# A kernel of two transformer blocks: attention computed by pairs of heads, with transposed outputs and the group norm applied after the output product

### What is the reference?

```python
p = softmax(s)                      # swa: with a sink logit as one more column
o_a, o_b, o_c = ...                 # na 256 wide, mla 384 wide, swa 384 wide
o = jnp.concatenate([rms_norm(o_a, gn[:A_W]),
                     rms_norm(o_b, gn[A_W:A_W + B_W]),
                     rms_norm(o_c, gn[A_W + B_W:])], axis=-1)
h = h + o @ w_out[l]
h = h + expert_choice_ffn(rms_norm(h, ffn_norm[l]), ...)
# block one: mix = concatenate([attn_out, u * (W_s layer_norm(vs) + b)]) @ w_out
```

### What does the change do?

Attention now goes by pairs of heads. Scores of the two heads are products over rows 0 to 63 and 64 to 127 (for mla both over 96 rows); the padded copies are gone. Turned probabilities of two query tiles are kept side by side; the values (64 columns) are the weights, and 256 columns of probabilities stream past, the two heads writing the two halves of PSUM's partitions, so the output comes transposed. The inverse sums are spread over 64 columns, turned on TensorE, copied by ScalarE and multiplied in by VectorE. The outputs of the second block go to xT directly; GpSimd squares and gains them, products with a column of ones sum the squares, and w_out is applied by groups, whose factor 1/rms goes in as VectorE adds each result to h (24 additions of 128x512 in place of 8). The four bias tables of "na" are loaded behind the last mla pair and prepared by GpSimd; the gated unit's layer norm goes from VectorE to GpSimd.

```diff
+            def attention(pairs, sg, l=0):
+
+                units = [(n, kind, i, t) for n, (kind, i) in enumerate(pairs) for t in range(T)]
+                for s in range(len(units) + 3):
+                    if s < len(units):
+                        n, kind, i, t = units[s]
+                        k0, k1 = first_key(kind, t) * P, end_key(kind, t) * P
+                        if s >= 2:
+                            pe.wait_ge(sg["prob"].sem, sg["prob"].at(2 * s - 2, l))
+                        for j in range(2):
+                            pe.matmul(bank[2 * (s % 2) + j][:, 0:k1 - k0], queries(kind, i, j)[:, t * P:(t + 1) * P],
+                                      keys(kind, i, j)[:, k0:k1], start=True, stop=True).then_inc(sg["score"].sem, 1)
+                    if 1 <= s <= len(units):
+                        u = s - 1
                         n, kind, i, t = units[u]
...
+                        for j in range(2):
+                            pe.wait_ge(sg["prob"].sem, sg["prob"].at(2 * u + j + 1, l))
+                            if u >= 1:
+                                copied = sg["pt_a" if j else "pt_v"]
+                                pe.wait_ge(copied.sem, copied.at(u, l))
+                            for c in range(end_key(kind, t) - first_key(kind, t)):
+                                mm = pe.transpose(bank[4 + j][:, c * P:(c + 1) * P], prob[u % 2][j][:, c * P:(c + 1) * P],
+                                                  ident)
+                            mm.then_inc(sg["turned"].sem, 1)
+                    if s >= 5 and s % T == 1:
+                        inverses(sg, s // T - 1, rb1 if pairs is PAIRS1 else rb2, l)
+                    if s >= 3:
+                        m, second = divmod(s - 3, 2)
+                        n, kind, i, _ = units[2 * m]
+                        tp = m % 2
+                        chunks = both_tiles(kind, tp)
+                        if not second:
+                            pe.wait_ge(sg["pt_v"].sem, sg["pt_v"].at(2 * m + 2, l))
+                            pe.wait_ge(sg["pt_a"].sem, sg["pt_a"].at(2 * m + 2, l))
+                            if tp == 0 and n >= 1:
+                                pe.wait_ge(sg["inverse_ok"].sem, sg["inverse_ok"].at(n, l))
+                        h0 = (len(chunks) + 1) // 2
+                        for x in range(h0, len(chunks)) if second else range(h0):
+                            c, ts = chunks[x]
+                            for j in range(2):
+                                o = split(bank[6 + n % 2][HD * j:HD * j + HD, :], t=T)[:, ts[0]:ts[-1] + 1, :]
+                                pt = turned_probs(kind, m, j)[:, c, ts[0] - 2 * tp:ts[-1] + 1 - 2 * tp, :]
+                                mm = pe.matmul(o, values(kind, i, j, c), pt, start=(x == 0), stop=(x == len(chunks) - 1))
+                        if second:
+                            mm.then_inc(sg["pv"].sem, 1)
+
+            def inverses(sg, n, rb, l):
+
+                pe.wait_ge(sg["inverse"].sem, sg["inverse"].at(n + 1, l))
+                if n >= 1:
+                    pe.wait_ge(sg["head_out"].sem, sg["head_out"].at(n, l))
+                for t in range(T):
+                    mm = pe.transpose(bank[6 + (n + 1) % 2][:, t * P:(t + 1) * P], rb[:, t * P:(t + 1) * P], ident)
+                mm.then_inc(sg["inverse_mm"].sem, 1)
...
-                for n in range(2 * T):
-                    t, half = divmod(n, 2)
-                    pairs = [(oT2[:, k, t * P:(t + 1) * P], slot[4 + half][:, k, :]) for k in range(K)]
-                    (product(bank[n][:, :], pairs) if n else
-                     first_product(bank[n][:, :], pairs, gnm["a"], gnm["v"], l)).then_inc(wo2_mm.sem, 1)
-                pe.wait_ge(h2_sum.sem, h2_sum.at(2 * T, l))
+                for g, ks in enumerate(GROUPS2):
+                    pe.wait_ge(gained.sem, gained.at((3, 6, 8)[g], l))
+                    for y in range(2 * T):
+                        n = 2 * T * g + y
+                        t, half = divmod(y, 2)
+                        if n == 4:
+                            pe.wait_ge(att2["inverse_ok"].sem, att2["inverse_ok"].at(len(PAIRS2), l))
+                        if n == 5:
+                            pe.wait_ge(att2["head_out"].sem, att2["head_out"].at(len(PAIRS2), l))
+                        if n >= 6:
+                            pe.wait_ge(h2_sum.sem, h2_sum.at(n - 5, l))
+                        product(bank[WO2[n % 6]][:, :], [(xT[:, k, t * P:(t + 1) * P], slot[4 + half][:, k, :])
+                                                         for k in ks]).then_inc(wo2_mm.sem, 1)
+                    if g == 0:
+                        pe.wait_ge(squared.sem, squared.at(3, l))
+                        sums(2, bank[5][:, 0:T]).then_inc(ss_mm.sem, 1)
+                pe.wait_ge(h2_sum.sem, h2_sum.at(6 * T, l))
...
+                def exps(s, j):
+
+                    n, kind, i, t = units[s]
+                    w, at = (end_key(kind, t) - first_key(kind, t)) * P, column(n, j, t)
+                    p = prob[s % 2][j][:, 0:w]
+                    act.wait_ge(sg["shifted"].sem, sg["shifted"].at(2 * s + j + 1, l))
+                    if kind == "mla":
+                        if s >= 2:
+                            act.wait_ge(sg["turned"].sem, sg["turned"].at(2 * (s - 2) + j + 1, l))
+                        act.activation(p, bank[2 * (s % 2) + j][:, 0:w], ACT.Exp, bias=negmax[:, at:at + 1],
+                                       accum_out=total[:, at:at + 1]).then_inc(sg["prob"].sem, 1)
+                    else:
+                        act.activation(p, p, ACT.Exp, bias=negmax[:, at:at + 1], scale=-1.0,
+                                       accum_out=total[:, at:at + 1]).then_inc(sg["prob"].sem, 1)
+
+                for s in range(len(units) + 3):
+                    if pairs is PAIRS1 and s == GATE_STD:
                         act.wait_ge(g1_var.sem, T)
                         act.activation(std[:, 0:T], mv[:, 1:8:2], ACT.Sqrt, bias=eps_ln).then_inc(g1_std.sem, 1)
...
+                    if s >= 6 and s % T == 2:
+                        n = s // T - 1
+                        act.wait_ge(sg["inverse_mm"].sem, sg["inverse_mm"].at(n + 1, l))
+                        if n >= 1:
+                            act.wait_ge(sg["head_out"].sem, sg["head_out"].at(n, l))
+                        act.activation(r1 if pairs is PAIRS1 else r2, bank[6 + (n + 1) % 2][:, :], ACT.Copy)\
+                           .then_inc(sg["inverse_ok"].sem, 1)
+                    if s < len(units):
+                        exps(s, 0)
+                    if 1 <= s <= len(units):
+                        u = s - 1
                         n, kind, i, t = units[u]
...
+                        act.wait_ge(sg["turned"].sem, sg["turned"].at(2 * u + 2, l))
+                        if u >= 4:
+                            act.wait_ge(sg["pv"].sem, sg["pv"].at(u // 2 - 1, l))
+                        k0, k1 = first_key(kind, t), end_key(kind, t)
+                        act.activation(turned_probs(kind, u // 2, 1)[:, k0:k1, t % 2, :],
+                                       split(bank[5][:, 0:(k1 - k0) * P], c=k1 - k0), ACT.Copy)\
+                           .then_inc(sg["pt_a"].sem, 1)
...
+
+                units = [(n, kind, i, t) for n, (kind, i) in enumerate(pairs) for t in range(T)]
+                rb, r = (rb1, r1) if pairs is PAIRS1 else (rb2, r2)
+                for s in range(len(units) + 4):
+                    beside(s)
+                    if s < len(units):
+                        n, kind, i, t = units[s]
+                        w = (end_key(kind, t) - first_key(kind, t)) * P
+                        if kind == "na" and t == 0:
+                            v.wait_ge(bias_ready.sem, bias_ready.at(2 * i + 2, l))
+                        for j in range(2):
+                            hd, at = head_of(kind, i, j), column(n, j, t)
+                            v.wait_ge(sg["score"].sem, sg["score"].at(2 * s + j + 1, l))
+                            if kind != "mla":
+                                v.nop(nofuse=True)
+                            x = bank[2 * (s % 2) + j][:, 0:w]
+                            if kind == "mla":
+                                v.tensor_reduce(negmax[:, at:at + 1], x, AX_X, ALU.max, negate=True)\
+                                 .then_inc(sg["shifted"].sem, 1)
+                            else:
+                                if s >= 2:
+                                    v.wait_ge(sg["turned"].sem, sg["turned"].at(2 * (s - 2) + j + 1, l))
+                                    v.nop(nofuse=True)
+                                rows = (lambda y: split(y, r=GH)) if kind == "na" else (lambda y: y)
+                                v.tensor_tensor_reduce(out=rows(prob[s % 2][j][:, 0:w]), in0=rows(x),
+                                                       in1=table(kind, hd, t), scale=1.0,
```

(156 more changed lines are left out.)

292 lines of the change are left out of this document (91 added, 201 removed).

### Where does the old version spend its time?

How to read it: one execution, slowest core, us unless ns; L and a number is a source line. 1 busy time by engine, 2 the same in 40 slices (tenths; PEclk the granted TensorE clock), 3 DMA queues, 4 the chain that set the end, 5 groups by cost and what they waited for, 6 DMA issues and landing times.

```text
span 2345.9 us, 24685 instructions
## 1 busy us (share of the span) xinstructions
PE 2106.2 (90%) x9256; PEld 1033.7 (44%) x9256; DVE 631.9 (27%) x1280; ACT 425.7 (18%) x888; POOL 100.4 (4%) x139
## 2 busy tenths in 40 slices
PE   7997969888199998879999999899999699999996
PEld 3445434333144665334444443345764344444442
DVE  2215331110523454311111111143552301111112
ACT  0014011111121353101111111211451111111111
POOL 3000011111000000000000000000000000000000
PEclk9999979999599999989999999999999799999998
DMA  9021049998811201259999999612010299999996
GB/s 341 1 91 74 18 168 424 424 421 330 299 53 71 53 1 17 95 222 429 428 429 429 429 428 427 221 68 88 1 17 2 107 429 428 429 429 428 429 428 255
DMA packets 69458, 578.22 MB, mean 246 GB/s; under 512 B 8400, under 2 KB 12560, under 8 KB 36224
## 3 DMA queue, kind: packets, MB, share of 16 engines
q1 hardware_dynamic: 58544, 547.64, 56.2%
q0 software_dynamic: 9744, 25.31, 3.7%
q10 hardware_dynamic: 1088, 4.19, 0.5%
HBM read 572.91 MB, written 12.58 MB: 250 GB/s over the span
## 4 chain that ended last, share of the span: by engine, by line
PE 54%; issue 25%; DMA 15%; DVE 4%; ACT 1%; SPq 0%; DVEq 0%; POOLq 0%; ACTq 0%; POOL 0%
PE bank L713 29%; PE bank L784 9%; DMA ring<-in_w_up 7%; DMA ring<-in_w_gate_up 5%; PE bank L750 4%; PE bank L777 3%; PE bank L756 2%; PE bank L739 2%; PE bank L818 2%; DMA arena<-rows_x,arena 1%; PE bank L728 1%; DMA ring<-in_w_down 1%; DMA ring<-in_w_in 1%; DVE h L1740 0%; ACT probs L1155 0%
## 5 line engine op out<-in xcount | busy, mean ns | idle before, releaser
L784 PE MATMUL bank<-ring,arena 128*64 128x512 f32 x3072 | 669.8, 594 | 11.7 <-DMA ring<-in_w_up 5.7
L784 PEld LDWEIGHTS bank<-ring,arena 128*64 128x64 f32 x3072 | 217.1, 137 | 448.0 <-issue 422.6
L713 PE MATMUL bank<-xT_or_o,ring 128*128 128x512 f32 (+1 forms) x528 | 231.5, 593 | 0.0
L777 PE MATMUL bank<-ring,arena 128*64 128x512 f32 x768 | 184.5, 635 | 34.6 <-DMA ring<-in_w_gate_up 23.1
L1480 DVE TENSOR_TENSOR arena<-arena,bank 128x512 f32<-128x512 f32 x32 | 22.0, 688 | 614.2 <-PE bank L784 614.2
L713 PE MATMUL bank<-arena 128*128 128x128 f32 (+4 forms) x1228 | 174.9, 298 | 5.4 <-DVE arena L1447 4.7
L713 PEld LDWEIGHTS bank<-arena 128*128 128x128 f32 (+1 forms) x1228 | 150.5, 197 | 46.6 <-issue 42.5
L713 PE MATMUL bank<-ring,arena 128*128 128x512 f32 x352 | 154.7, 602 | 3.5 <-issue 3.5
L713 PEld LDWEIGHTS bank<-xT_or_o,ring 128*128 128x128 f32 (+1 forms) x528 | 97.4, 185 | 130.0 <-issue 127.8
L713 PE MATMUL bank<-arena,probs 128*128 128x128 f32 x1040 | 145.7, 279 | 0.6 <-ACT probs L1167 0.6
L750 PE MATMUL bank<-arena 96*128 96x512 f32 (+4 forms) x320 | 139.4, 519 | 2.3 <-DVE arena L1817 1.6
(11 more groups left out here) (270 smaller groups left out, 1458.0 us busy)
## 6 DMA issues: line engine op xcount, KB each, us to landing
ring<-in_w_down SPq DMA_DIRECT2D x80, 2048.0 KB, 18.5
ring<-in_w_gate SPq DMA_DIRECT2D x64, 2048.0 KB, 20.1
ring<-in_w_up SPq DMA_DIRECT2D x64, 2048.0 KB, 23.1
ring<-in_w_gate_up SPq DMA_DIRECT2D x32, 2048.0 KB, 20.5
ring<-in_w_in SPq DMA_DIRECT2D x8, 2048.0 KB, 21.3
ring<-in_w_out SPq DMA_DIRECT2D x6, 2048.0 KB, 20.7
arena<-rows_y ACTq DMA_DIRECT2D x4, 1024.0 KB, 13.0
tables<-in_second_const POOLq DMA_DIRECT2D x3, 1328.0 KB, 13.4
```

The lines of the kernel that those rows point to most:

```text
L713: mm = pe.matmul(o, lhs, rhs, start=(i == 0), stop=(i == len(pairs) - 1))
L777: mm = pe.matmul(o[C * n:C * n + C, :], lhs, rhs, start=(i == 0), stop=(i == len(pairs) - 1))
L784: mm = pe.matmul(o[C * half:C * half + C, :], lhs[k], krows[s0 + part][:, k - 4 * part, half * 512:(half + 1) * 512], start=(k == 0), stop ...
```

### What were the times without the change?

| what | value |
|---|---|
| time, median of 3 runs | 2347.82 us (2344.72 to 2349.68) |
| the profiled execution | 2347.68 us, span 2345.9 us |
| granted TensorE clock, mean | 0.957 |
| TensorE busy (PE) | 2106.2 us, 90% |
| VectorE busy (DVE) | 631.9 us, 27% |
| ScalarE busy (ACT) | 425.7 us, 18% |
| GpSimd busy (POOL) | 100.4 us, 4% |
| DMA | 578.22 MB, mean 246 GB/s |

### What was predicted before the run?

Attention was taken as bound by TensorE, the limit then moving. Block one's 20 us plus two layers of 33 + 7 - 5 us gave a 90 us gain: 2260 us, between 2222 and 2295.

### Did it help?

Faster: a run takes 1.6% less time than it did.

The kernel after takes 2312.36 us (median of 4 runs, 2303.87 to 2313.13), the one before 2346.28 us beside it: a measured ratio of 0.9843, with a 95% interval of 0.983 to 0.9857 (the two medians alone give 0.9855). The change gains 34 us; 90 us had been forecast.

The account below looks back on a forecast made before the run.

Parts of the forecast that it names:

- the price of a pair's step on VectorE: In na: two passes of 0.69 us, a copy, a quarter of a reciprocal and a multiplication, about 2.6 us.
- the limit: In attention: TensorE bounds before; after, the limit moves, VectorE and ScalarE each costing about 2.6 us a step in na.
- The value products of a pair: For mla and na: values as weights, two heads side by side, halve the product from 2.2 to about 1.1 us.
- The steps: Attention by pairs: 3.6 us for mla, 2.8 na, 2.3 swa and dilated, from 4.5, 4.4, 3.3 and 3.9.
- its own terms: Attention gains: 10 + 12 + 11 = 33 us a layer from 12, 8 and 12 steps; block one's 16 steps, 20 us.
- The way to be slower that was named: Pair handoffs do not overlap: 80 steps take about 5.0 us, not 4.05; near 2400 us; chance of slower 0.04.
- halves of the array overlap: Scores on two row halves were taken to overlap, as column halves do, for dilated, swa and na; no row showed it.
- behind the last head: The last head's turning, its waits and 32 transposes go, less a longer drain: 7 us gained a layer.
- The bias tables: Four tables, loaded only behind mla, hold na up some 5 us a layer.

### Why was the prediction wrong: the wide reciprocal was priced at a fifth of its time?

2260 us had been forecast, 2312.36 us were measured. The main cause: the change lets VectorE take the reciprocal of 128x512 elements once for each pair of heads, 20 times, and that instruction takes 3.35 us. With this one instruction replaced by a reciprocal of the 8 sums (0.20 us) and a copy that spreads them (0.43 us where nothing disturbs it), and all else of the change kept, the kernel took 2269.46 us, 42.9 us less and within the forecast range of 2222 to 2295 us. That is 78 us below the kernel before, so 12 of the 90 us are missing for other reasons.

- **The step that failed** was the price of a pair's step on VectorE: two passes of 0.69 us, a copy, and a quarter of a reciprocal and of a multiplication, about 2.6 us for the neighbourhood heads. The sum leaves room for the reciprocal only as one more pass of some 0.7 us, a quarter of it 0.17 us; it measured 3.35 us, a quarter 0.84 us. With that the same sum gives 3.3 us a step, above the 2.8 us that had been forecast; from one turning of the inverses to the next, a pair of neighbourhood heads took 3.47 us a step. The kernel before held both the price and the warning: four reciprocals of 128x512 in its projections took 3.353 us each, the forty of 128x4 in attention 0.178 us. The forecast used no row of a reciprocal.
- **Why a slow instruction off the bottleneck costs time.** VectorE works in order, so the scores of the next tile wait behind the reciprocal; ScalarE waited 3.55 us and TensorE 2.64 us behind one of them. The granted clock fell with the waits: 0.92 in the window stretch and 0.86 in block one's, against 1.00 and 0.97 before and 1.00 and 0.96 with the small reciprocal, so that TensorE did part of the work at 1.2 GHz. How much of the loss is the clock's was not taken apart; in the neighbourhood stretch it stayed at 1.00 in spite of waits of 1.3 to 2.2 us. With the reciprocal done twice the kernel took 2404.11 us (a single run), 92 us more for 67 us of added VectorE work (20 x 3.35), at a mean clock of 0.933 in place of 0.952.
- **Where it costs nothing.** The latent heads, whose scores do not share the array in this kernel, keep TensorE busy for 3.8 us a step, and VectorE for 30.3 of their stretch's 42.4 us. With the wide reciprocal left in the latent pairs alone the kernel took 2272.9 us, the same within the intervals as with the small one everywhere (ratios to before of 0.9677 and 0.9674). So the loss came from the window, neighbourhood and dilated heads: forecast to gain 11, 12 and 20 us in a layer or block, their stretches were shorter by none, 3.1 and 9.4 us. With the small reciprocal, the window stretch was 30.6 us (from 40.2 before), 9.5 of the 11 us, and block one's attention 43.3 us (from 66.9), 23.6 us where 20 had been forecast.
- **Mis-sized: the products, and with them the limit.** The value products of a pair were to fall from 2.2 to 1.1 us. That priced them by busy time in which one record overlaps the next; by the start of what follows them they took 1.80 us before and 1.01 us after, a gain of 0.79 us. The steps were forecast at 3.6 us for latent, 2.3 for window and 2.8 for neighbourhood heads. A latent step took 3.96 us with its share of the turned inverses, from 4.39, so that 12 of them gained some 5 us and not 10; the latent stretch did shrink from 51.5 to 42.4 us, near the forecast 10, but part of that is work moved behind the stretch's end. With the small reciprocal four window steps took 10.3 us (2.57 each) and four neighbourhood steps 13.0 us (3.25 each). Nor did the limit move to VectorE, as forecast, once its reciprocal was small: in the window stretch TensorE was busy for 29.8 and VectorE for 23.0 of 30.6 us. The latent steps alone fell some 5 us a layer short, 10 of the missing 12 us; the other misses and gains nearly cancel.
- **The sum was lower than its own terms.** Steps times gains give 10.8, 12.8 and 12 us a layer where 10, 12 and 11 were added up, and for block one 16 x 1.6 = 25.6 us where 20 was taken; with the terms as they stood the forecast gain would have been 101 us, further off. That the total with the small reciprocal came within 12 us of 90 is in part luck: steps that gained too little met a sum that had been cut short.
- **The way to be slower that was named** was that the handoffs of a pair do not overlap, at 5.0 us a step (80 x 0.95 us more give about 2420 us by the forecast's other terms, not 2400). It did not come: from one turning of the inverses to the next, the steps of the kernel after took 3.2 to 4.0 us. What did hold them up was one instruction of one engine.
- **Right: halves of the array overlap.** Of scores on two row halves no row before gave a price: two heads of 512 keys took 1.13 us, one head before 1.02 us.
- **Right, a little small: behind the last head.** 11.0 us between the last value product and the first product with w_out became 1.8 us; 7 us were forecast, with a longer drain taken off.
- **Missed, small:** the stretch from the first product with w_out to the turning of the next norm took 59.2 us in place of 56.0 in the last layer; TensorE then waited 3.1 us on the last addition to h, before the change 0.9 us.
- **The bias tables** were forecast to hold the neighbourhood heads up by 5 us a layer. In the kernel after they do not, because the slow window stretch hides their loading. Once the reciprocal was small, VectorE stood 3.8 us for them and the neighbourhood stretch stayed at 35.6 us, with a spread copy of 2.03 us and a clock of 0.90 in it: the wait was real and was masked.
- **Not forecast:** in the profiled execution of the kernel after, VectorE lost 5.0 us more at the turn from the first layer to the second; see below.

By the Trainium skill, page "VectorE: DVE Perf Modes", section "First, the fixed hardware budget", the reciprocal is an iterative division with a repeat count of 8, while an addition needs one of the eight slices. The rows agree in kind: the reciprocal took 3.35 us, additions and other passes over 128x512 elements 0.69 us (a ratio of 4.9), and the copy between the same two tiles 0.43 us (a ratio of 7.8).

### What carries over to other kernels?

Price an operation by a row of the same operation at the same size: a reciprocal is paid by the element (0.20 us for 128x8, 3.35 us for 128x512), so take it on the few sums and spread the result with a copy. Before moving work into a stage, compare its single longest instruction with the slack of its in-order engine in that stage, not only the sum: the same 3.35 us was free where TensorE had 3.8 us a step to do and cost time and clock where it had less. Price products by the distance to what follows them, not by busy times that overlap. When one bottleneck is removed, look again for waits that it hid; here the bias tables came up next.

### What did the runs show of the hardware that was not expected?

VectorE, at the turn of the loop over the layers in the kernel before, by its timeline:

```profile
1488.06 0.18 DVE L1769 COPY small<-small 128x33 f32 x1 [5.97 <-issue]
```

And in the kernel after:

```profile
1464.30 0.18 DVE L1842 COPY small<-small 128x33 f32 x1 [5.94 <-issue]
1469.48 0.17 DVE L1844 TENSOR_SCALAR small<-small 128x6 f32<-128x6 f32 x1 [5.00 <-issue]
```

Both stand about 6 us, waiting for nothing that the profile shows, and the kernel after 5.0 us once more at the next instruction. The three other profiles (small reciprocal everywhere, small outside the latent pairs, wide twice) have the first gap and not the second, so the second goes with an execution or a layout, and its cause stays open. By the Trainium skill, page "Runtime: NRT & Kernel Launch", section "Instruction fetch mechanics", a taken branch whose target is outside the loaded pages stalls the engine until they are fetched; the first gap, behind the loop's branch, would fit that, and no run here tests it.

A copy of 128x512 from small sums to SBUF took 0.43 us alone and 2.03 us while GpSimd worked on 128x896 tiles; passes of VectorE that read PSUM (0.69 us) kept their time beside the same work of GpSimd. That the two engines' access to SBUF is the reason was not tested.
